# Loading the first inputs of a transformer-like layer in one ordered queue, and opening the first sums early

## The edit

All early loads of x and of weights are issued by GpSimd, in one falling order of priority: x chunk 0; then four times a quarter of the scale weights (256 columns of `w_ada`, two of the eight feature tiles) and the quarter of the B/C weight whose rows are those feature tiles; x chunk 1; the weight of the x columns; x chunk 2; the shift weights. Chunk 0's four B/C sums are four PSUM banks, to which each quarter adds 8 matmuls when it is there. Chunk 1 is transposed and scaled in halves of 256 tokens. The x columns are projected from the scaled `hT` too, without the shift, so their shift goes through the conv's bias and pads as that of B and C; the order of the projections becomes B/C of chunks 0 and 1, x columns of 0 and 1, then both for chunk 2, then `shift_h`, the dt columns and all convs. The eight `xbcR` rows are now eight buffers instead of four, and the rows of `wBC` and `xbcR` are padded to multiples of 64 bytes.

```diff
-        return dma(SP, dst, x_d[t0 * 128:(t0 + 2) * 128, :].rearrange("(j p) f -> p j f", p=128), "x%d_%d" % (ck, half), after=after)
-
-    P.prio = 1.5e5
-    x_load(0, 0)
-    x_load(0, 1)
+        return dma(POOL, dst, x_d[t0 * 128:(t0 + 2) * 128, :].rearrange("(j p) f -> p j f", p=128), "xin%d_%d" % (ck, half), after=after)
+
+    lp = [1.5e5]
+
+    def seq_prio():
+        lp[0] -= 1e3
+        P.prio = lp[0]
+
+    for half in range(2):
+        seq_prio()
+        x_load(0, half)
+    P.prio = 0.0
...
-    def mod_slot(wv, ft0):
+    def mod_slot(wv, ft0, nj=4):
         b = nb()
-        for j in range(4):
+        for j in range(nj):
             for kt in range(8):
                 mm(PS(b, 2, j * 2), wv[:, kt, j * 128:(j + 1) * 128], scv3[:, kt, :], kt == 0, kt == 7)
...
-    wx1 = V(110 * K, 8 * 520, BF16).rearrange("p (k n) -> p k n", k=8)
+    wx1 = V(110 * K, 8 * 544, BF16).rearrange("p (k n) -> p k n", k=8)[:, :, 0:520]
...
+    def x_transposed_half(ck, half, dst):
+        nonlocal nn
+        for k2 in range(4):
+            b = nb()
+            for kk in range(2):
+                for j in range(2):
+                    tr(PS(b, 128, kk * 256 + j * 128), xst[ck * 4 + half * 2 + j][:, (k2 * 2 + kk) * 128:(k2 * 2 + kk + 1) * 128])
+            src = PS(b).rearrange("p (k t) -> p k t", k=2)
+            d_ = dst[:, k2 * 2:k2 * 2 + 2, half * 256:half * 256 + 256]
+            if nn % 2 == 0:
+                act(d_, src, AF.Copy)
+            else:
+                cp(d_, src)
+            nn += 1
+
...
-    for n_, ft0 in enumerate((8, 12)):
-        P.prio = 1e5 - 1e4 * n_
-        wa[ft0] = mod_load(ft0)
     wBC = wx1
-    P.prio = 5e4
-    dma(POOL, wBC, w_in_d[:, 3072:3592].rearrange("(k p) n -> p k n", p=128), "wBC")
-    bc_op = P.ops[-1]
+    wsc = []
+    for q in range(4):
+        if q % 2 == 0:
+            base = o_ring + (ring_n[0] % 4) * SLOT
+            ring_n[0] += 1
+        wsc.append(V(base + (q % 2) * 4096, 2048, BF16).rearrange("p (k n) -> p k n", k=8))
+        seq_prio()
+        dma(POOL, wsc[q], w_ada_d[:, 1024 + q * 256:1280 + q * 256].rearrange("(k p) n -> p k n", p=128), "wsc%d" % q)
+        seq_prio()
+        dma(POOL, wBC[:, q * 2:q * 2 + 2, :], w_in_d[q * 256:q * 256 + 256, 3072:3592].rearrange("(k p) n -> p k n", p=128), "wBC%d" % q)
+    for half in range(2):
+        seq_prio()
+        x_load(1, half)
+    seq_prio()
     dma(POOL, V(1536, 256, BF16), cb_d[:, 0:256], "c1")
+    seq_prio()
+    wxs = w_slot(w_in_d, 2560)
+    for half in range(2):
+        seq_prio()
+        x_load(2, half)
     P.prio = 0.0
-    xl = [x_load(ck, half, after=[bc_op]) for ck in (1, 2) for half in range(2)]
-    for ft0 in (0, 4):
-        wa[ft0] = w_slot(w_ada_d, ft0 * 128, after=[xl[1]])
     xTf = V(132 * K, 8 * NT, F32).rearrange("p (k t) -> p k t", k=8)
+    bset[0] = [4, 5, 6, 7]
+    sc1p3 = sc1p[:].rearrange("p (k c) -> p k c", c=2)
     x_transposed(0, xTf[:, :, 0:512])
-    bset[0] = [4, 5, 6, 7]
-    for ft0 in (8, 12):
-        mod_slot(wa[ft0], ft0)
-        ts(sc1p[:, (ft0 - 8) * 2:(ft0 - 4) * 2], modT[:, ft0 * 2:(ft0 + 4) * 2], 1.0, ALU.add)
-    bset[0] = [0, 1, 2, 3]
     sh1 = modT[:, 0:16].rearrange("p (k c) -> p k c", c=2)
-    sc1p3 = sc1p[:].rearrange("p (k c) -> p k c", c=2)
     shb = small(32, BF16)
-    nbias = small(8)
...
-    def hT_chunk(ck):
+    nbias = small(16)
+
+    def h_scaled(kt, t0, n):
         nonlocal nn
-        cond = 0 if ck < 2 else 1
-        tsl = slice(ck * 512, (ck + 1) * 512)
-        if ck > 0:
-            x_transposed(ck, xTf[:, :, tsl])
-        for kt in range(8):
-            if nn % 2 == 0:
-                act(hT[:, kt, tsl], xTf[:, kt, tsl], AF.Copy, scale=sc1p3[:, kt, cond:cond + 1])
-            else:
-                ts(hT[:, kt, tsl], xTf[:, kt, tsl], sc1p3[:, kt, cond:cond + 1], ALU.mult)
-            nn += 1
+        cond = 0 if t0 < 1024 else 1
+        if nn % 2 == 0:
+            act(hT[:, kt, t0:t0 + n], xTf[:, kt, t0:t0 + n], AF.Copy, scale=sc1p3[:, kt, cond:cond + 1])
+        else:
+            ts(hT[:, kt, t0:t0 + n], xTf[:, kt, t0:t0 + n], sc1p3[:, kt, cond:cond + 1], ALU.mult)
+        nn += 1
...
-        for j in range(4):
+        for j in range(8):
+            wj = wxs if j < 4 else wBC
             for kt in range(8):
-                mm(PS(6, 4, j * 4), wBC[:, kt, j * 128:(j + 1) * 128], shb[:, kt * 4:(kt + 1) * 4], kt == 0, kt == 7)
-        p4 = PS(6, 16).rearrange("p (j s c) -> p j s c", j=4, s=2)
+                mm(PS(6, 4, j * 4), wj[:, kt, (j % 4) * 128:(j % 4 + 1) * 128], shb[:, kt * 4:(kt + 1) * 4], kt == 0, kt == 7)
...
-    xbcR = [V(110 * K + 8 * 520 * 2 + i * 3100, XW, BF16) for i in range(4)]
+    xbcR = [V(192 * K + i * 3136, XW, BF16) for i in range(4)] + [V(110 * K + 8 * 544 * 2 + i * 3136, XW, BF16) for i in range(4)]
...
+        xbc_evac(b, ct, ck)
+
+    def xbc_evac(b, ct, ck):
...
-    convb = lambda ct: [cols[:, C_CONVB + ct:C_CONVB + ct + 1]] * 2
-    def zero_pads(r):
-        for (c0_, c1_) in ((0, 2), (1026, 1030), (1286, 1290), (1546, 1548)):
-            memset(xbcR[r][:, c0_:c1_], 0.0, eng=POOL)
...
-    for ck in range(3):
-        hT_chunk(ck)
-        for ct in (4, 5, 6, 7):
-            xbc_proj(wBC, ct - 4, ct, ck)
-    wxs = w_slot(w_in_d, 2560, after=[xl[3]])
+
+    for q in range(4):
+        mod_slot(wsc[q], 8 + q * 2, 2)
+        ts(sc1p[:, q * 4:q * 4 + 4], modT[:, (8 + q * 2) * 2:(10 + q * 2) * 2], 1.0, ALU.add)
+        for kt in (q * 2, q * 2 + 1):
+            h_scaled(kt, 0, 512)
+            for j in range(4):
+                mm(PS(j), wBC[:, kt, j * 128:(j + 1) * 128], hT[:, kt, 0:512], kt == 0, kt == 7)
+    for ft0 in (0, 4):
+        seq_prio()
+        wa[ft0] = mod_load(ft0)
     xs_op = P.ops[-1]
+    P.prio = 0.0
+    for j in range(4):
+        xbc_evac(j, 4 + j, 0)
+    for half in range(2):
+        x_transposed_half(1, half, xTf[:, :, 512:1024])
+        for kt in range(8):
+            h_scaled(kt, 512 + half * 256, 256)
+    for j in range(4):
+        for half in range(2):
+            for kt in range(8):
+                mm(PS(j, 256, half * 256), wBC[:, kt, j * 128:(j + 1) * 128], hT[:, kt, 512 + half * 256:768 + half * 256], kt == 0, kt == 7)
+        xbc_evac(j, 4 + j, 1)
+    bset[0] = [0, 1, 2, 3]
+    for ck in (0, 1):
+        for ct in range(4):
+            xbc_proj(wxs, ct, ct, ck)
+    bset[0] = [4, 5, 6, 7]
+    x_transposed(2, xTf[:, :, 1024:1536])
+    for kt in range(8):
+        h_scaled(kt, 1024, 512)
+    bset[0] = [0, 1, 2, 3]
+    for ct in (4, 5, 6, 7):
+        xbc_proj(wBC, ct - 4, ct, 2)
+    for ct in range(4):
+        xbc_proj(wxs, ct, ct, 2)
     shift_h()
     for t in range(NTT):
         for kt in range(8):
             mm(PS(7, 8, t * 8), hT[:, kt, t * 128:(t + 1) * 128], wBC[:, kt, 512:520], kt == 0, kt == 7)
     cp(dtraw[:], PS(7, 96))
...
-    for ct in (4, 5, 6, 7):
+    tt(cb3, nbias[:].rearrange("p (j c) -> p j c", c=2), cwsum[:].unsqueeze(2).to_broadcast([128, 8, 2]), ALU.mult)
+    tt(cb3, cols[:, C_CONVB:C_CONVB + 8].unsqueeze(2).to_broadcast([128, 8, 2]), cb3, ALU.subtract)
+    for ct in (4, 5, 6, 7, 0, 1, 2, 3):
+        if ct < 4:
+            taps(ct)
         for c, c0_, c1_ in ((0, 0, 2), (0, 1026, 1028), (1, 1028, 1030), (1, 1286, 1290), (1, 1546, 1548)):
-            cp(xbcR[ct % 4][:, c0_:c1_], nbias[:, (ct - 4) * 2 + c:(ct - 4) * 2 + c + 1].to_broadcast([128, c1_ - c0_]))
-        conv(ct, [cbias[:, (ct - 4) * 2 + c:(ct - 4) * 2 + c + 1] for c in range(2)])
-    for ct in range(4):
-        taps(ct)
-        zero_pads(ct)
-        for ck in range(3):
-            xbc_proj(wxs, ct, ct, ck)
-        conv(ct, convb(ct))
-    wm24 = w_slot(w_ada_d, 3072, after=[xs_op])
-    wz = w_slot(w_in_d, 2048, after=[xs_op])
-    wm28 = w_slot(w_ada_d, 3584, after=[xs_op])
+            cp(xbcR[ct][:, c0_:c1_], nbias[:, ct * 2 + c:ct * 2 + c + 1].to_broadcast([128, c1_ - c0_]))
+        conv(ct, [cbias[:, ct * 2 + c:ct * 2 + c + 1] for c in range(2)])
+    wm24 = w_slot(w_ada_d, 3072)
+    wz = w_slot(w_in_d, 2048)
+    wm28 = w_slot(w_ada_d, 3584)
```

More of the change, by code:

```diff
@@ L619, in x_load @@
         dst = V(62 * K + t0 * 4 * K, 2048, F32).rearrange("p (j f) -> p j f", j=2)
-        return dma(SP, dst, x_d[t0 * 128:(t0 + 2) * 128, :].rearrange("(j p) f -> p j f", p=128), "x%d_%d" % (ck, half), after=after)
-    P.prio = 1.5e5
-    x_load(0, 0)
-    x_load(0, 1)
+        return dma(POOL, dst, x_d[t0 * 128:(t0 + 2) * 128, :].rearrange("(j p) f -> p j f", p=128), "xin%d_%d" % (ck, half), after=after)
[7 more added lines that the diff above has]
+    P.prio = 0.0
     act(scv[:], cols[:, C_CVEC:C_CVEC + 16], AF.Silu)
     scv3 = scv[:].rearrange("p (k c) -> p k c", c=2)
-    def mod_slot(wv, ft0):
+    def mod_slot(wv, ft0, nj=4):
         b = nb()
-        for j in range(4):
+        for j in range(nj):
             for kt in range(8):
```

(47 more changed lines are left out.)

## The computation

```
mod = silu(cond) @ w_ada + b_ada                 # shift1, scale1, gate1, shift2, scale2, gate2
h   = x * (1 + scale1) + shift1
P   = h @ w_in                                   # columns q | k | v | g | z | x | B | C | dt
xbc = silu(conv5(P[x, B, C]) + conv_b)           # centred, per channel, 5 taps
ssd = bidirectional scan over x, B, C, dt, gated by z
ret = bidirectional retention over q, k, v, gated by g
x   = LN1(ALPHA * x + gate1 * (concat(ret, ssd) @ w_out))
x   = LN2(ALPHA * x + gate2 * SwiGLU(x * (1 + scale2) + shift2))
```

## Baseline

| what | value |
|---|---|
| time, median of 4 runs | 756.34 us (755.27 to 756.8) |
| the profiled execution, its time / span of its slowest core | 755.92 us / 754.9 us |
| spans of the 8 cores | 745.9 to 754.9 us |
| PE busy | 697.0 us (92%) |
| DVE, ACT, POOL busy | 48%, 44%, 34% |
| DMA of the core, mean | 92 GB/s |

### One profiled run, no edit

How to read it: one execution, slowest core, us unless ns; L and a number is a source line. 1 busy time by engine, 2 the same in 40 slices (tenths; PEclk the granted TensorE clock), 3 DMA queues, 4 the chain that set the end, 5 groups by cost and what they waited for, 6 DMA issues and landing times.

```text
span 754.9 us, 13080 instructions; the slowest of 8 cores (745.9 to 754.9 us)
## 1 busy us (share of the span) xinstructions
PE 697.0 (92%) x4406; PEld 365.0 (48%) x4406; DVE 364.8 (48%) x747; ACT 329.3 (44%) x626; POOL 258.2 (34%) x243
## 2 busy tenths in 40 slices
PE   0589999999999998997989999999999999999995
PEld 0446555655565553555544544444444444444442
DVE  1338226344689989477676312112112211078766
ACT  1238449668786465968496211111111110032211
POOL 4011230086465868867949920200000000000000
PEclk9999899899999999998999999999999999999998
DMA  7999923029282093973004962674443330322121
GB/s 151 150 265 144 174 49 49 9 56 160 38 132 39 1 183 105 288 155 111 1 30 61 180 95 36 87 102 56 56 57 56 57 56 1 83 85 112 56 84 56
DMA packets 62321, 69.21 MB, mean 92 GB/s; under 512 B 6160, under 2 KB 51888, under 8 KB 62256
## 3 DMA queue, kind: packets, MB, share of 16 engines
q0 software_dynamic: 46752, 38.36, 35.8%
q1 hardware_dynamic: 15504, 30.01, 12.2%
HBM read 98.32 MB, written 8.40 MB: 141 GB/s over the span
## 4 chain that ended last, share of the span: by engine, by line
PE 83%; DMA 6%; issue 4%; ACT 3%; DVE 3%; POOL 0%; ACTq 0%; DVEq 0%; SPq 0%; POOLq 0%
PE psum L440 82%; DMA arena<-w_in 4%; ACT arena L454 3%; PE psum L507 2%; DMA arena<-x 1%; DVE arena L474 1%; DVE arena L481 1%; DVE arena L486 1%; ACT L454 0%; POOL arena L501 0%; DVE arena L491 0%; POOL arena L474 0%; DVE psum L474 0%; ACTq L329 0%; DVEq L329 0%
## 5 line engine op out<-in xcount | busy, mean ns | idle before, releaser
L440 PE MATMUL psum<-arena 128*128 128x512 bf16 (+7 forms) x4200 | 670.0, 318 | 40.8 <-DMA arena<-w_ada 23.2
L440 PEld LDWEIGHTS psum<-arena 128*128 128x128 bf16 (+2 forms) x4200 | 339.2, 100 | 365.3 <-issue 68.0
L454 ACT ACTIVATE arena<-psum 128x512 bf16<-128x512 f32 (+2 forms) x228 | 128.6, 588 | 235.8 <-PE psum L440 224.7
L474 POOL TENSOR_TENSOR arena<-arena 128x512 bf16<-128x512 bf16 (+3 forms) x154 | 199.3, 1318 | 91.6 <-ACT arena L454 39.1
L454 ACT ACTIVATE arena<-arena 128x512 bf16<-128x512 f32 (+7 forms) x256 | 133.5, 545 | 138.8 <-DVE arena L486 68.7
L474 DVE TENSOR_TENSOR arena<-arena,psum 128x512 bf16<-128x512 bf16 (+3 forms) x115 | 83.8, 737 | 220.9 <-PE psum L440 201.0
L474 DVE TENSOR_TENSOR arena<-psum,arena 128x512 f32<-128x512 f32 (+3 forms) x116 | 71.8, 632 | 35.6 <-PE psum L440 31.1
L454 ACT ACT_TABLE_LOAD x34 | 43.6, 1283 | 26.1 <-PE psum L440 16.9
L474 DVE TENSOR_TENSOR psum<-psum,arena 128x512 f32<-128x512 f32 x56 | 37.3, 693 | 27.6 <-PE psum L440 21.6
L454 ACT ACTIVATE arena<-psum,arena 128x512 bf16<-128x512 f32 (+1 forms) x48 | 33.4, 707 | 21.2 <-PE psum L440 17.9
L507 PE MATMUL psum<-arena 128*128 128x128 f32 (+2 forms) x206 | 34.0, 305 | 8.1 <-ACT arena L454 3.8
(11 more groups left out here) (19 smaller groups left out, 67.6 us busy)
## 6 DMA issues: line engine op xcount, KB each, us to landing
arena<-w_ada POOLq DMA_DIRECT2D x12, 1024.0 KB, 18.2
arena<-x SPq DMA_DIRECT2D x6, 1024.0 KB, 14.4
arena<-w_in POOLq DMA_DIRECT2D x6, 1024.0 KB, 11.4
arena<-x SPq DMA_DIRECT2D x12, 512.0 KB, 5.8
arena<-w_gate POOLq DMA_DIRECT2D x11, 512.0 KB, 5.7
arena<-w_up POOLq DMA_DIRECT2D x11, 512.0 KB, 8.3
y<-arena SPq DMA_DIRECT2D x11, 512.0 KB, 2.7
arena<-w_down POOLq DMA_DIRECT2D x5, 1024.0 KB, 8.6
```

Source lines behind the costliest of these rows:

```text
L440: return P.op(PE, lambda e: e.matmul(out, lhsT=lhsT, rhs=rhs, start=start, stop=stop), [lhsT, rhs], [out], c)
L454: return P.op(ACT, lambda e: e.activation(out=out, in_=in_, func=func, **kw), [in_] + [v_ for v_ in (bias, scale) if isap(v_)], [out] + ([ ...
L474: return P.op(veng(eng), lambda e: e.tensor_tensor(out=out, in0=in0, in1=in1, op=op), [in0, in1], [out], vcost(eng, out, [in0, in1]))
```

## On the chip

The edit cost 1.7% of the run time.

The changed kernel takes 769.69 us (median of 7 runs, 768.43 to 771.36; one more took 767.19) against 756.6 us for the kernel before in the same comparison: slower by 13.1 us, ratio 1.0172 with a 95% interval of 1.0156 to 1.0188.

What follows compares the result with a forecast made beforehand. TensorE, busy 92% of the span and idle most at the start, was taken as the bound; a head start of 4 to 5 us, against 1 us of tiny matmuls and some shift-weight wait, gave 752 us, range 748 to 757.

Steps and rivals of the forecast that it cites:

- From 73.56 on TensorE works almost without a gap, so an earlier start of that stretch should reach the end nearly whole.: TensorE from 73.56 us on: almost gapless, so a head start of about 4 to 5 us should reach the end nearly whole.
- The strongest way to the other side: Shift matmuls ordered before their weights land: TensorE idles some 5 us, clock falls, 759 us; slower overall given chance 0.17.
- I expect the last B/C piece near 35 to 36 us, as before.: Start: same bytes needed and DMA engines already full, so the last B/C weight piece lands near 35 to 36 us.
- Chunk 0's sums end near 40 us instead of 44: 4 us gained.: Chunk 0's B/C sums: three quarters run as pieces arrive, the last eight matmuls end near 40 us, 4 us gained.
- Chunk 1's sums end near 53 us instead of 57.: Second x chunk in at about 44 us instead of 46, first half transposed earlier; sums end near 53 instead of 57.2.
- The head start of 4 to 5 us.: Lead after the B/C sums of chunks 0 and 1, expected to stay about 4 to 5 us.
- The x columns as filler while the third x chunk lands: After chunk 1's sums, x columns are ready to fill TensorE while the third x chunk and shift weights land.
- The dip of the clock at 70 to 80 us may keep or go.: Stretch from 70 to 80 us, granted clock 0.66 before: may keep or lose its dip; no size given.

## Review

### Why the prediction was wrong

I predicted 752 us (748 to 757) and the kernel takes 769.7 us, 13.1 us more than before.

**The main cause of the slowdown is the weight of the z columns, which arrives 30 us later because its buffer slot is read longer.** Weights go round four slots, and the change moves the x-column weight to the third place in that round. The z weight, next in that slot, can be issued only when the last x-column product has been computed: at 100.88 us instead of 72.10. It lands 12.96 us after that, and on the slowest core TensorE is idle for 7.8 of the 60 us between 100 and 160 us, where it was for 0.9 before. Exchanging the two lines that hand out these slots, and nothing else, took the time from 769.7 to 763.2 us: 6.5 of the 13.1 us, or 5.8 by the ratios to the kernel before. The wait for the weight itself is only part of this (none to 2.94 us by core, 1.5 on average); a wait of 3.4 us for VectorE on each core fell to 0.8 with the exchange too, and how much of the gain is the landing and how much the scheduler's new order was not separated.

**The second cause is a state buffer.** A store of the SSD state is issued at 174.20 us, between two weight loads (172.35 and 176.33 us), and takes 16.0 us to land; before, it was issued ahead of such loads, and the stores took 2.6 to 3.0 us. The load of the next state into the same buffer waits for it, and TensorE stands still for 4.56 us on the slowest core. A buffer of its own for that state took 4.1 us off the kernel with the exchanged slots (to 759.0 us), and 4.1 us off the changed kernel alone. Both together give back 10.7 of the 13.1 us. The last 2.4 us were not traced to one cause.

Point by point:

- *"From 73.56 on TensorE works almost without a gap, so an earlier start of that stretch should reach the end nearly whole."* This is the step that failed: the head start that was to be carried to the end met a wait that this order of loads makes. A gapless engine in the kernel before means that everything it needed had landed in time in that order of loads. The change reordered these loads, and I followed the shift weights and the third x chunk only, not the weights behind them. The work done is 3.3 us ahead at 100 us and 4.8 us behind at 160.
- *The strongest way to the other side, that the shift weights come late, 5 us of idle and the lower clock, 759 us.* Right in kind, a weight in the reordered queue that isn't there, and wrong in which one: TensorE runs from 66.14 to 102.2 us without a gap, at a granted clock of 1.00 from 60 to 80 us. It was the z weight, 30 us further on.
- *"I expect the last B/C piece near 35 to 36 us, as before."* This term failed too: the forecast counted the bytes and put the smaller pieces at nothing. In four quarters the weight's last packet lands at 39.2 us (mean of the cores; before 34.3). With the scale weights and the B/C weight in two halves each instead, and nothing else edited, it lands at 35.6 us, so the delay lies in the pieces and not in the bytes.
- *Chunk 0's sums end near 40 us instead of 44: 4 us gained.* They end at 43.2 us. That three quarters of them run early was right, and the late last piece took nearly all of it.
- *Chunk 1's sums end near 53 us instead of 57.* Most of them, 51 of 64 matmuls, end at 55.9 us, the rest between 68.7 and 72.0 us, behind x columns that the scheduler put ahead. They follow the second x chunk, which starts its transposes at 43.97 us (46.16 before), at a granted clock of 0.83 from 40 to 60 us. The clock was not what held them up: in the kernel with the exchanged slots, extra matmuls kept it at 1.00 there, these 51 matmuls ended at 53.8 us with and without them (mean of the cores), and the kernel took 765.2 us against 763.2 without.
- *The head start of 4 to 5 us.* At 66 us the work done is 42.9 us both before and after. The head start was nil. In the kernel with the exchanged slots, the state's own buffer and the first weights in halves it is 2.6 us, and that kernel takes 751.2 us, ratio to before 0.9941 [0.9921, 0.996]. This is near the time I forecast, and not for my reason: halves in place of quarters took 7.8 us off (6.9 by the ratios), of which the start explains 2.3.
- *The x columns as filler while the third x chunk lands* held: with the x columns put back behind the shift, on the kernel with the exchanged slots, the kernel took 767.6 us instead of 763.2.
- *The dip of the clock at 70 to 80 us may keep or go.* It went: the granted clock is 1.00 from 60 to 80 us where it was 0.66 at 70 to 80. From 66 to 100 us it is 1.00 on every core, where the cores before had 0.94 on average and 0.8 us more of idle; 0.06 of 33 busy us is 2 us, so most of the 3.3 us of lead at 100 us comes from there.

What stays open: the last 2.4 us, and why halves alone gave only about 1.3 us, but 7 to 8 us once the z weight and the state were cured. The lead of the halves alone holds to 200 us (5.0 us) and is gone by 260 us (208.8 us of work, 210.0 with quarters). Of the 6.2 us that it loses against the changed kernel there, 3.4 are longer waits of TensorE for VectorE: 2.45 and 2.72 us on each core, against 0.28 and 1.50. No run took them out.

### What to carry to other kernels

Where weights go round a ring of slots, moving one load moves its slot's next user as well: write down for each slot who reads it last and who wants it next, and give the next needed weight the slot that comes free first. A stretch without gaps is gapless only for the order of loads that it was measured with, so before a head start is carried through to the end, every later landing in that stretch has to be found again in the new order. A small store whose buffer is wanted again soon is worth a buffer of its own if it can be issued among large loads.

### What the runs showed of the hardware

A store of the SSD state took five times as long to land when it was issued among large loads. The view of that tile for the kernel before:

```profile
DMA to landing us min/median/max: 2.6/2.9/3.0
```

and for the changed kernel:

```profile
DMA to landing us min/median/max: 2.6/10.4/16.0
```

The store is issued by SyncE and the loads by GpSimd, so a queue of its own did not keep it clear of them. The longest store took 12.0 to 16.0 us on the eight cores of the changed kernel and 2.9 to 3.3 us on those of the kernel before. With the slots exchanged and a buffer of its own for the state, one store still took 13.2 us; nothing waited for it. The Trainium skill, "DMA: Bandwidth & Descriptors", section "Issuing engines are not separate DMA queues", says that transfers started by different engines run on the same 16 DMA engines and interleave; the 16.0 us here agree with that.

Narrow rows cost more per byte than I had thought. The quarters of the scale weights make 4,096 packets of 512 bytes on a core, the halves 2,048 of 1 KB. In the packet records they took 73.4 ns each on average in the changed kernel and 117.2 ns in the one with nothing but halves. On 16 engines that is 4096 x 73.4 / 16 = 18.8 us against 2048 x 117.2 / 16 = 15.0 us, 3.8 us more; the last packet of the B/C weight was measured 3.6 us later (39.2 against 35.6 us, means of the cores). The first numbers are an estimate, and the number of pieces was not varied apart from the width of their rows. The Trainium skill, "DMA: Bandwidth & Descriptors", section "Specifications", gives 512 bytes as the least transfer for the full rate of the line; the packets here, which are cast from fp32 on the way, do not bear that out, as those of 512 bytes moved 7.0 bytes per ns (512 / 73.4) and those of 1 KB 8.7 (1024 / 117.2).

VectorE can be slow beside GpSimd. Leading into TensorE's wait before 158 us in the changed kernel, four operations on 128x128 took VectorE 1.08 to 1.16 us each while GpSimd's tensor operations ran beside them, and the fifth, without one, 0.28 us. In the kernel with halves alone, two operations on 128x1024 took 3.25 and 4.06 us, leading into TensorE's two waits for VectorE, with GpSimd's operations beside them for 2.2 and 3.3 us of it, and the others of that form 0.68 to 1.66 us. Not every operation beside GpSimd was slowed, and no run tried to keep the two apart.

Keeping TensorE's clock up bought nothing where loads set the pace: at a granted clock of 1.00 instead of 0.73 and 0.84 from 20 to 60 us, the third chunk's transposes ended at 63.9 us on the slowest core of both kernels.
